# One transfer of 13.2 KB rows for the halo's x and the head, ahead of the weights in the long rows

### What does this kernel compute?

```python
def reference(x, a_w_in, a_sinks, a_w_out, ..., ln_g, ln_b, ffn_w_gate_up, ffn_w_down):
    y = swa_sink_attention(x, a_w_in[0], a_sinks[0], a_w_out[0])
    x = layer_norm(DEEPNORM_ALPHA * x + y, ln_g[0, 0], ln_b[0, 0])
    return layer_norm(DEEPNORM_ALPHA * x + swiglu_ffn(x, ffn_w_gate_up[0], ffn_w_down[0]), ln_g[0, 1], ln_b[0, 1])

def swiglu_ffn(x, w_gate_up, w_down):
    g, u = jnp.split(x @ w_gate_up, 2, axis=-1)
    return (jax.nn.silu(g) * u) @ w_down

def swa_sink_attention(x, w_in, sinks, w_out):
    q, k, v = jnp.split(x @ w_in, [Q_DIM, Q_DIM + KV_DIM], axis=-1)
    ...   # keys and values of the own block of 128 and of the one before
    s = jnp.where(valid, s * ATTN_SCALE - slopes * dist, -jnp.inf)
    m = jnp.maximum(s.max(-1, keepdims=True), sink)
    p = jnp.exp(s - m)
    p = p / (p.sum(-1, keepdims=True) + jnp.exp(sink - m))
    ...   # o = p @ v
    return o.reshape(B, S, Q_DIM) @ w_out
```

### What was edited?

The halo's x and the head are stored ahead of the weights in each core's long rows, the halo first. A row is then 2,048 columns of halo, 1,264 of head, 16 of zeros, and the weights from column 3,328 (13,312 bytes) on; the zeros behind the weights grow from 1,024 to 1,792 columns, so the distance from row to row is 349,184 columns (1,364 KiB) in place of 345,088 (1,348 KiB). In SBUF the head's tile lies right behind the ring's last piece, where the halo's x goes, so that one transfer with rows of 13,248 bytes fills both. One semaphore takes the place of two.

```diff
--- before.py
+++ after.py
@@ -22,7 +22,9 @@
 MASKED = 1.0e30
 BANK = 512
 
-ROW_GAP = 1024
+WEIGHTS_AT = 3328
+
+ROW_GAP = 1792
 PIECE_COLS = 4 * BANK
 
 
@@ -70,7 +72,7 @@
     return loads
 
 
-def trunk_rows(nc, head_rows, x_halo, ln2_in, w_rows, ff_chunks, out):
+def trunk_rows(nc, ln2_in, rows, ff_chunks, out):
     T = out.shape[0] // 2
     D = 2 * out.shape[1]
     KD = D // P
@@ -124,9 +126,13 @@
 
         return min(m for m in range(-1, n) if AT[n + 1] - AT[m + 1] <= IN_FLIGHT)
 
+
+
+    HEAD = KD * T + KEYS + KVH * PAIRS + 2 * KD
+    OWN = PIECE_COLS + HEAD
+
     def source(n):
-
-        return w_rows[:, AT[n]:AT[n + 1]]
+        return rows[:, WEIGHTS_AT + AT[n]:WEIGHTS_AT + AT[n + 1]]
 
     with ExitStack() as ctx:
         def sb(name, shape, dt=F32, scope=ctx):
@@ -135,13 +141,15 @@
         def sem(name):
             return ctx.enter_context(nc.semaphore(name))
 
-        raw = sb("raw", [P, RAW, PIECE_COLS])
+
+        ring = sb("ring", [P, RAW * PIECE_COLS + HEAD])
+        raw = ring[:, 0:RAW * PIECE_COLS].rearrange("p (s c) -> p s c", c=PIECE_COLS)
+        head = ring[:, RAW * PIECE_COLS:]
         ident = sb("ident", [P, P])
         alpha_ident = sb("alpha_ident", [P, P])
         half_sum = sb("half_sum", [P, P])
         pick = sb("pick", [4, 2, P])
         eps = sb("eps", [P, 1])
-        head = sb("head", [P, KD * T + KEYS + KVH * PAIRS + 2 * KD])
         y_row = sb("y_row", [P, D // 2])
         ln2 = sb("ln2", [P, 2, D // 2])
         stats = sb("stats", [P, len(SEGMENTS), 6])
@@ -180,7 +188,6 @@
 
 
         assert KD * HALO == PIECE_COLS
-        ring = raw[:, :, :].rearrange("p s c -> p (s c)")
         xh = raw[:, RAW - 1, :].rearrange("p (k t) -> p k t", t=HALO)
 
 
@@ -199,7 +206,6 @@
 
         raw_in = [sem(f"raw_in{s}") for s in range(RAW)]
         head_in = sem("head_in")
-        xh_in = sem("xh_in")
         ln2_rows_in = sem("ln2_rows_in")
         out_sent = sem("out_sent")
         w_used = sem("w_used")
@@ -266,8 +272,7 @@
 
         @block.sync
         def _(sp):
-            sp.dma_start(head[:, :], head_rows).then_inc(head_in, 16)
-            sp.dma_start(xh, x_halo).then_inc(xh_in, 16)
+            sp.dma_start(ring[:, (RAW - 1) * PIECE_COLS:], rows[:, 0:OWN]).then_inc(head_in, 16)
             for n, load in enumerate(LOADS):
                 last = load.first + load.count - 1
                 if last == RAW - 1:
@@ -718,7 +723,6 @@
             for i, piece in enumerate(STREAM):
                 if piece.kind == "kv" and piece.part == 0:
                     pe.wait_ge(head_in, 16)
-                    pe.wait_ge(xh_in, 16)
                 if piece.kind == "o" and piece.part == 0:
                     pe.wait_ge(o_cols_made, piece.chunk + 1)
                 if piece.kind == "gu" and piece.chunk == 0 and piece.part % 4 == 0:
@@ -827,10 +831,12 @@
             name, parts = of_kind[piece.kind]
             rows.append(shared[name][parts * piece.chunk + piece.part])
     rows.append(np.zeros((P, ROW_GAP), np.float32))
-    shared = {"ln2": shared["ln2"], "w_rows": np.concatenate(rows, axis=1)}
+    weights = np.concatenate(rows, axis=1)
+    shared = {"ln2": shared["ln2"]}
     sinks = np.repeat(np.asarray(inputs["a_sinks"])[0].reshape(-1, 2).T, T, axis=0)
     ln1 = np.stack([np.asarray(inputs[n])[0, 0].reshape(2, KD // 2, P).transpose(2, 1, 0) for n in ("ln_g", "ln_b")],
                    axis=1).reshape(P, 2 * KD)
+    own_gap = WEIGHTS_AT - (PIECE_COLS + KD * T + HALO + T + sinks.shape[1] + ln1.shape[1])
     maps = []
     for core in range(N_CORES):
         own = np.arange(core * T, (core + 1) * T)
@@ -839,14 +845,14 @@
         seen = (apart >= 0) & (apart < WINDOW) & (keys >= 0)[None, :]
         maps.append(shared | {
 
-            "head": np.concatenate([columns_of(x[own]).reshape(P, KD * T),
-                                    np.tile(np.where(seen, apart, MASKED).astype(np.float32), (2, 1)), sinks, ln1],
-                                   axis=1),
-            "x_halo": columns_of(x[keys[:HALO] % S]),
+            "rows": np.concatenate([columns_of(x[keys[:HALO] % S]).reshape(P, PIECE_COLS),
+                                    columns_of(x[own]).reshape(P, KD * T),
+                                    np.tile(np.where(seen, apart, MASKED).astype(np.float32), (2, 1)), sinks, ln1,
+                                    np.zeros((P, own_gap), np.float32), weights], axis=1),
         })
 
     nc = bacc.Bacc("TRN2", target_bir_lowering=False, num_devices=1)
-    order = ["head", "x_halo", "ln2", "w_rows"]
+    order = ["ln2", "rows"]
     args = [nc.dram_tensor(f"in_{n}", maps[0][n].shape, F32, kind="ExternalInput").ap() for n in order]
     result = nc.dram_tensor("out_rows", (2 * T, D // 2), F32, kind="ExternalOutput").ap()
     trunk_rows(nc, *args, ff_chunks, result)
```

### What did one profiled run look like?

The page is one execution under the profiler, slowest core; times in us unless marked ns, Lnnn a source line. Parts: engine busy times, 40 slices in busy tenths (PEclk is TensorE's granted clock), DMA queues, the critical chain, the costliest instruction groups (busy, mean ns, idle before and its releaser), DMA issues.

```text
span 533.6 us, 4192 instructions; the slowest of 8 cores (531.0 to 533.6 us)
## 1 busy us (share of the span) xinstructions
PE 400.9 (75%) x1824; PEld 149.2 (28%) x1824; DVE 35.8 (7%) x115; ACT 32.4 (6%) x81; POOL 25.7 (5%) x47
## 2 busy tenths in 40 slices
PE   5799999997988685867657667666767677776594
PEld 1343334632322341312212213212212122221141
DVE  2001042303100000000000000000000000000003
ACT  0000031310010000000000000000000000000010
POOL 6830000000000000000000000000000000000000
PEclk9989899997788989898998998989899988898987
DMA  8999999999999999999999999999999999999992
GB/s 238 339 340 345 339 343 345 336 340 349 344 335 348 345 343 346 346 346 346 338 348 344 341 349 346 344 341 346 345 334 343 353 339 351 341 351 344 348 331 103
DMA packets 13705, 178.66 MB, mean 335 GB/s; under 512 B 1524, under 2 KB 1780, under 8 KB 3064
## 3 DMA queue, kind: packets, MB, share of 16 engines
q1 hardware_dynamic: 13536, 178.32, 97.2%
q10 hardware_dynamic: 152, 0.08, 0.1%
HBM read 177.87 MB, written 0.52 MB: 334 GB/s over the span
## 4 chain that ended last, share of the span: by engine, by line
DMA 92%; PE 6%; DVE 1%; issue 0%; SPq 0%; DVEq 0%
DMA raw<-in_w_rows 92%; PE ps L582 4%; PE ps L587 2%; PE ps L619 1%; DVE y_row L553 0%; DVE y_row L542 0%; DVEq L131 0%; PE ps L684 0%; SPq L270 0%; SPq L269 0%; SPq L280 0%; SPq L282 0%; DVE stats L487 0%; DVE meanvar L489 0%; DVE rstd L504 0%
## 5 line engine op out<-in xcount | busy, mean ns | idle before, releaser
L597 PE MATMUL ps<-raw,x1t 128*64 128x512 f32 x704 | 183.0, 668 | 76.6 <-DMA raw<-in_w_rows 75.9
L597 PEld LDWEIGHTS ps<-raw,x1t 128*64 128x64 f32 x704 | 54.3, 151 | 197.9 <-issue 111.4
L607 PE MATMUL ps<-raw,hm 128*64 128x384 f32 (+2 forms) x480 | 81.2, 483 | 33.9 <-DMA raw<-in_w_rows 33.8
L607 PEld LDWEIGHTS ps<-raw,hm 128*64 128x64 f32 x480 | 34.3, 144 | 86.5 <-issue 71.2
L597 PE MATMUL ps<-raw,head 128*64 128x512 f32 x128 | 31.6, 636 | 0.0
L607 PE MATMUL ps<-raw,o_cols 128*64 128x512 f32 x128 | 31.5, 631 | 0.0
L528 DVE TENSOR_TENSOR hm<-sg,ps 128x256 f32<-128x256 f32 x11 | 4.6, 421 | 372.5 <-ACT sg L392 372.5
L385 ACT ACTIVATE gu_rows<-ps 128x512 f32<-128x512 f32 x11 | 6.6, 597 | 320.6 <-PE ps L597 320.6
L325 POOL TENSOR_TENSOR y_row<-y_row,ln 128x384 f32<-128x384 f32 x1 | 1.0, 994 | 497.4 <-ACT y_row L417 497.4
L582 PE MATMUL ps<-raw 128*128 128x512 f32 x32 | 18.9, 747 | 5.9 <-DMA raw<-in_w_rows 5.9
L320 POOL TENSOR_SCALAR bias<-head 64x192 f32<-64x192 f32 x32 | 21.9, 684 | 5.5 <-DMA head<-in_head 2.9
(11 more groups left out here) (76 smaller groups left out, 111.4 us busy)
## 6 DMA issues: line engine op xcount, KB each, us to landing
raw<-in_w_rows SPq DMA_DIRECT2D x82, 2048.0 KB, 24.4
raw<-in_w_rows SPq DMA_DIRECT2D x4, 512.0 KB, 22.4
raw<-in_w_rows SPq DMA_DIRECT2D x2, 768.0 KB, 21.4
raw<-in_x_halo SPq DMA_DIRECT2D x1, 1024.0 KB, 8.8
head<-in_head SPq DMA_DIRECT2D x1, 632.0 KB, 6.1
raw<-in_w_rows SPq DMA_DIRECT2D x2, 256.0 KB, 22.6
out_rows<-y_row SPq DMA_DIRECT2D x1, 256.0 KB, 2.2
out_rows<-y_row SPq DMA_DIRECT2D x1, 192.0 KB, 2.1
```

What stands on the lines that cost most here:

```text
L597: step = nc.tensor.matmul(ps[half(h), bank, :], lhs(piece.part, b), slot[:, columns(2 * b + h)], start=first, stop=last)
L607: step = nc.tensor.matmul(ps[half(h), bank, 0:width], lhs, slot[:, cols], start=first, stop=last)
```

### How long did it take before?

| | |
|---|---|
| time, median of 3 runs | 535.32 us (534.89 to 535.73) |
| the profiled execution | 535.7 us, span 533.6 us on the slowest core |
| spans of the cores | 531.0 to 533.6 us |
| busy share | PE 75%, PEld 28%, DVE 7%, ACT 6%, POOL 5% |
| DMA | 178.66 MB in 13,705 packets, mean 335 GB/s |
| chain that ended last | DMA 92%, PE 6%, DVE 1% |

### What did the forecast say?

The prediction took transfers of the long rows as the bound: start-up, 178.66 MB over the rate, and an untouched tail. From 535.3 us it took 0.4 us for a better opening, giving 534.9 us, range 532.3 to 538.0 us.

### Did it help?

Run time went up by 0.99%.

The changed kernel takes 540.53 us (median of 6 runs; the kernel before took 535.22 us in the same session). The ratio is 1.0099, 95% interval 1.0083 to 1.0116: it is slower by 5.3 us. One of the six runs, 552.72 us, stands outside the ratio: two of its cores, 6 and 7, needed 550.5 and 550.6 us.

A forecast was written before the change was run, and what follows sets the result against it.

The forecast's parts named there:

- The bounding stage: Whole kernel: transfers of the long rows are 92% of the chain of waits; one per cent of the rate is about 5 us.
- The bulk of the loads keeps its length: Stream of weight loads: length unchanged despite the new pitch; median load expected still 24.4 us from issue to landing.
- The other side of its argument: Chained loads, 479 us: shifted starts or new pitch cost 0.7%, 3.4 us, giving 538.3 us; chance of slower by over 0.2% 0.25.
- The 0.4 us from a better opening: Opening, 2 to 6 us: 13.2 KB rows win back part of the 0.5 us that 4 to 6 us falls short.
- The earlier issue of the first weight load: Start-up: one issue of 0.41 us removed, first weight load at about 1.2 us, not 1.64; alone hidden, engines already full.
- The later head costs nothing: Head lands at about 10 us, not 6.9; GpSimd's bias products begin 3 us later, end near 34 us, ahead of scores.

### Why was the prediction wrong?

The forecast was 534.9 us, no clear change; measured were 540.5 us, outside the range of 532.3 to 538.0 us.

**The main cause: the row distance.** To make room for the halo's x and the head, the change lengthens the distance from one of the 128 rows to the next from 1,348 to 1,364 KiB. At that distance the same 16 KB pieces are read more slowly: from 30 to 60 us the cores read 333 to 339 GB/s, not 342 to 344, and from 50 to 450 us 341 to 344, not 344 to 345. On the slowest core 1.9 us are lost in the first 60 us and 3.6 us (0.87%) in the next 17 chained loads. That distance given to the kernel before, with nothing else changed, made it 1.86% slower (1.31 to 2.41%) and the rate 337 to 341 GB/s. On the same chip the single transfer with the weights at the old distance read 343 to 344 GB/s and lost nothing (ratio 0.9988). On a second chip the changed kernel with 48 KiB more zeros behind each row, a distance of 1,412 KiB, ran as fast as the kernel before (ratio 1.0002, 0.9993 to 1.0012), with its single transfer and its weights still at byte 13,312, and a tensor made larger by two rows at the old distance cost nothing (0.9999). No kernel at 1,364 KiB was run beside these two, so that padding takes the loss back, and that a larger tensor isn't the reason, rest on the two chips being alike in this. The chip of the result's own session isn't on record; the kernel before took 534.89 to 535.73 us there, as on the second chip (533.79 to 536.55) and not as on the first (536.96 to 539.11), which speaks for it.

**The bounding stage: right.** The prediction said that transfers set the end and that 1% of the rate is about 5 us. The loss was 1.0% and 5.3 us.

**"The bulk of the loads keeps its length": the step that failed.** It named the new pitch, had no row on it, and put its effect at zero in the likeliest case. The other side of its argument, the new pitch costs 0.7% of the rate and the time is 538.3 us, had the mechanism and was short in size: the loss was 1.0% and 540.5 us. It joined two things, the pitch and the rows' start off the 4 KiB grid. Only the first counts: with the weights moved to a start of 16 KiB, and the pitch still 1,364 KiB, the loss stayed at 0.85% (0.64 to 1.05%), and at 1,412 KiB the start at byte 13,312 did no harm. The range ended at 538.0 us, below even the 538.3 us of its own other side: it allowed 3 us for the whole effect, less than one per cent of a stream of 480 us. When a diff touches a quantity by which the whole stream scales, and no row bounds it, the range has to be wider than that.

**The 0.4 us from a better opening: not there.** The prediction read slow rates between 2 and 6 us and expected the longer rows to win back 0.4 us. The earliest stretches did improve. Windows (us, PE busy, clock, DMA share, GB/s), the changed kernel, core 7:

```profile
2.00:4.00 2.00, 0.00 (x0) 1.00 0.86 256
4.00:6.00 2.00, 1.91 (x3) 1.00 1.17 311
6.00:8.00 2.00, 2.00 (x4) 1.00 0.84 223
...
30.00:60.00 30.00, 30.00 (x134) 0.94 1.00 336
```

and the kernel before, core 3, from 6 to 8 us:

```profile
6.00:8.00 2.00, 2.00 (x4) 1.00 1.07 328
```

Before, the windows from 2 to 6 us moved 195 and 254 GB/s. So from 2 to 6 us the change is ahead by 2 x (61 + 57) = 236 KB, and in the next 2 us it falls back by 2 x 105 = 210 KB. The first weights are there at 17.55 us (1.17 + 16.38), 0.5 us later than before. Over all eight cores the changed kernel reads 223 GB/s in the first 8 us for 215, but 274 for 279 in the first 20 us, and its first product of keys and values starts at 17.05 us in the mean for 16.32. The earlier issue of the first weight load (1.17 us for 1.64) brought nothing either, though not because the engines were already full, as the prediction says: up to 2 us they moved 5 GB/s. Only the single transfer, with the weights left where they were, took 537.39 us beside 538.12 us (ratio 0.9988, 0.9975 to 1.0001), its first product at 16.68 us in the mean, where the kernel before at the new distance, with both transfers and on the same chip, had 16.50: a win of 0.4 us in the whole time is possible and not shown, and no earlier start of TensorE's work is seen. From 30 to 60 us the rate is already 336 for 344 GB/s; the new distance works from early on.

**The later head costs nothing: right.** GpSimd's first bias starts at 9.6 us, not 6.9, the last at 33.4 us, and the first use of one is at 65.4 us:

```profile
L325 POOL TENSOR_SCALAR bias<-ring x32: 681/684/719, 9.6 to 33.4; 64x192 f32<-64x192 f32 x32
L453 DVE CUSTOM_DVE_ANT_0 prob<-ps,bias x16: 350/354/358, 65.4 to 98.4; 128x192 f32<-128x192 f32 x16
```

(ns least/median/most, then the first and the last start in us).

**The lower clock is no cause.** In the changed kernel's profile the mean granted clock is 0.83 to 0.86 for 0.91 to 0.925 before, and TensorE is busy 428 us for 401. But it waits for the loads in both. With the weights moved to a start of 16 KiB, at the new distance, the clock was 0.92 to 0.94 and the loss 0.85%. With two rows of zeros added below the weights at the old distance, cores at 0.889 and at 0.936 ended within 0.5 us of each other. In one execution of the kernel before, cores 4 to 7 had 0.837 to 0.846, as low as in the changed kernel, and took 530.4 to 532.1 us; cores 0 to 3 had 0.884 to 0.901 and took 532.0 to 532.6 us.

**Where the distance bites.** Neither 1,348 nor 1,364 KiB is near a power of two, both are odd multiples of 4 KiB, and they stand about 1% apart; yet from 50 to 450 us the mean rate of the cores was 344.1 GB/s before the change and 342.4 after it. On one chip it was 343.3 GB/s with the single transfer at the old distance and 339.3 GB/s in the kernel before at the new one. The Trainium skill, "DMA: Bandwidth & Descriptors", section "Latency and other measured facts", says that copies in tiles of 128 rows of 16 KiB run at half rate at a row pitch of 4 MiB (103 for 214 GB/s) and that 4 KiB of padding brings the full rate back. The runs here agree that the pitch alone moves the rate; they differ in where, as no large power of two is near. The page takes its cause, streams that fall on the same memory channels in step, as an inference. These runs don't show it either.

What stays open: why 1,364 KiB is worse than 1,348 and 1,412 KiB (these two differ by 64 KiB, but four distances make no rule), the 0.25% at 1,604 KiB, and whether the second chip loses at 1,364 KiB as the first does.

### What carries over to other kernels?

In a kernel whose time is the streaming of one tensor of long rows, the distance between the rows is a parameter of its own: whatever is put into the rows changes it, and 16 KiB cost 1% here, more than the merged transfer could win. After such a change, time a few amounts of unread padding before the change itself is judged; here the kernel with 48 KiB more showed no loss, though on another chip. Run the bad and the mended distance on the same chip. To separate the parts, give the kernel before the new distance with unread zeros: one constant tells more than the whole diff.

### What did the runs show of the hardware?

- The rate depends on the row distance without order: ratios of 1.0099 and 1.0085 at 1,364 KiB, 1.0002 at 1,412 KiB, 1.0025 at 1,604 KiB, all with one tensor and one opening transfer, beside 1,348 KiB with the old ones. The last two were measured on another chip than the 1.0085, each against the kernel before on its own chip.
- At the bad distance pairs of cores (0 and 1, 2 and 3, and so on) can part from the others. In the kernel before with the distance alone changed, cores 2 and 3 took 548.5 and 546.6 us in one execution and cores 4 and 5 took 545.7 and 546.1 us, in another 4 and 5 took 546.6 and 547.5 us, in a third 6 and 7 took 544.7 and 545.8 us, and all the other cores 535.8 to 541.7 us. The clock of these slow cores was 0.916 to 0.935, that of the others 0.919 to 0.937. What its ratio of 1.0186 has above the 1.1% of the median core comes from that, as the time is the slowest core's. With the weights' start moved as well, still in a tensor of their own, one or two pairs took 543.8 to 548.8 us in four of five executions. The Trainium skill, "HBM Reference", section "Specifications (TRN2)", says that two cores share one memory domain and its bandwidth; that pairs are slow together agrees. In the changed kernel only cores 6 and 7 of its longest run did so (550.5 and 550.6 us), and with the weights at 16 KiB all cores kept within 536.7 to 540.7 us in four executions at the same distance. Why these were spared was not tried.
- A rate that is better for a few microseconds is not yet a gain: over the eight cores the changed kernel was ahead by 8 x 8 = 64 KB a core at 8 us (223 for 215 GB/s) and behind by 20 x 5 = 100 KB at 20 us (274 for 279 GB/s).
